# A hybrid trunk kernel: convolution and state mixer on rows of (8 tokens, 16 channels) instead of (4 tokens, 32 channels)

## The chip, the cores and the metric

The kernel runs on the eight cores of one Trainium2 chip, one batch element to a core, with no traffic between cores. The metric is the device time of one execution in microseconds, that of the slowest core. Engines are called as in the profile: PE (TensorE matmul), PEld (its weight loads), DVE (VectorE), ACT (ScalarE), POOL (GpSimd), SP (SyncE, which here only issues DMAs). Kernel lines are written L254 and so on; a helper that records an instruction gives its own line to all of them, so that groups are told apart by their tiles.

## The reference

Two layers on x of shape (8, 2048, 1024), then a last RMSNorm. In each layer the normalised input is projected to the inputs of three mixers and of three gates; the mixers' outputs are projected back, gated, summed and projected again; a SwiGLU feed-forward follows.

```python
def hybrid_layer(...):
    h = rms_norm(x, norm1)
    z = h @ w_in                       # 5120 columns: u_a 512 | v_b 1024 | u_c 512 | gates 3 x 1024
    gates = sigmoid(z[..., o3:] + b_gate).reshape(bsz, seq, 3, 1024)
    y_a = s5_mixer(u_a, ...) @ ssm_w_proj      # 32 groups of 16 channels, 64 complex states each
    y_b = conv_module(v_b, ...) @ ...          # GLU, 31-tap causal depthwise conv, LayerNorm, SiLU
    y_c = pool_mixer(u_c, ...)                 # causal means over 2, 4, 8, 16 tokens
    x = x + (gates[:, :, 0] * y_a + gates[:, :, 1] * y_b + gates[:, :, 2] * y_c) @ w_out
    h = rms_norm(x, norm2)
    return x + (silu(h @ w_gate) * (h @ w_up)) @ w_down
# s5_mixer: y = Re(C h) + D u with h a linear recurrence over tokens; g = gelu(y);
#           out = g * sigmoid(g @ w_glu + b_glu)
```

## The kernel before, in words

Activations lie with channels on the partitions. The 2048 tokens are cut into 256 chunks of 8. A *block* b (0 to 3) is a 512-column tile: two tokens of the 8, 256 chunks each (`H[:, b, kt]`). Before, block b holds tokens b and b + 4 of each chunk.

Everything is recorded into five streams (`pe`, `act`, `dve`, `pool`, `sp`) by small helpers (`tt`, `stt`, `actv`, `mm`, `dma`, `dmas`), and every engine runs its stream in the order in which the program wrote it. What the program text says next is what the engine does next, even if something later could already run. A record names the records it has to wait for. `dmas` (L265 to L273) issues several transfers that share one completion. Weights come as 512 KB tiles into six slots (`pump`, issued from POOL), in the order of `slot_order`. PSUM banks are handed out in turn (`bank`, four at once by `quad`); in the first part of the mixers only banks 4 to 7 are in turn, since 0 to 3 hold the state sums.

One layer runs in this order.

- `u_blk(b)`, `p_blk(b)`, `c_blk(b)`: input projections of the state mixer, the pooling mixer and the convolution, 8 matmuls per 128 channels. ACT (for `c_blk` DVE) writes the result into a staging tile `STG`, and `spread` copies it within SBUF into rows of (4 tokens, 32 channels): `UD`, `UC`, `HC`. Four (for `UC` eight) transfers a block, issued from SP, but for `UD` in layer 1 from ACT (`act if dst is UD and l else sp`).
- `st1(pt)`: per chunk, sums of 8 tokens into the 64 complex states (two matmuls of 128 rows each, weights `W1`). `scan(pt)`: the recurrence over the 256 chunks on DVE, written to `HPREV`. `st2(pt)`: the outputs within a chunk, weights `KM` for the inputs of the same chunk and `WC` for the state before it, in column tiles of 32. Then Gelu into `G`. All four `st2` stand after the scans.
- `conv(b)`: the 31 taps as nine matmuls of 128 x 32 for each of 4 x 4 channel groups and each block, four column tiles side by side. `ln_sum`, `ln_stat`, `ln_rs`, `ln_apply`, `ln_silu`: the LayerNorm over 512 channels, for each block by itself, so that block 0 can go all the way before block 3 has been convolved. `pool_edge`, `pool_sums(m)`: the pooling. `glu(b)`, `fold`.
- `merge(j, b)`: for 8 column tiles and 4 blocks three gates (8 matmuls each) and three projections (4 each), then `w_out`, the feed-forward (`up`, `down`) and the norm of the next layer.

The matrices of the state mixer (`W1`, `WC`, `K`) are worked out on the chip from the parameters by the generator `gens(l, begin)` (`powers`, `in_mats`, `out_mats`, `inside`): for layer 0 at the start, among the projections, for layer 1 during layer 0's feed-forward.

In the middle of the layer the program text reads, before:

```python
        st2(0); ln_sum(0); st2(1); ln_sum(1); pool_edge(); pool_sums(0); pool_sums(1)
        ln_stat(0); pool_sums(2); ln_stat(1); ln_rs(0); ln_rs(1); ln_apply(0)
        st2(2); pool_sums(3); st2(3); ln_apply(1); conv(2); ln_sum(2)
        glu(0); glu(1); conv(3); ln_sum(3); fold_scale(); glu(2); glu(3); fold(...)
        ln_stat(2); ln_stat(3); ln_silu(0); ln_silu(1); merge(0, 0, ...)
```

Of the kernel before, what the change touches and what calls it, by code (L numbers as in the profile page):

```python
# [5 lines left out]
F32 = mybir.dt.float32  # L6
# [6 lines left out]
NL = 2  # L13
# [81 lines left out]
def build_program():  # L95
# [10 lines left out]
    d_pt = din("ptaps", [128, NPT, 32])  # L106
    d_wgrp = din("wgrp", [NL, 128, 4, 128])
# [3 lines left out]
    s_w1 = nc.dram_tensor("w1_mid", [128, 16, 2, 2, 128], BF16, kind="Internal").ap()  # L111
    s_k = nc.dram_tensor("k_mid", [128, 16, 2, 128], BF16, kind="Internal").ap()
# [17 lines left out]
    def at(name, shape, dt, off):  # L130
# [5 lines left out]
    ONESH = at("onesh", [128], BF16, o_const + 1728)  # L136
    ONESF = at("onesf", [128], F32, o_const + 1984)
# [14 lines left out]
    UD = at("ud", [16, 2, 256], BF16, o_ra)  # L152
# [11 lines left out]
    HPREV = at("hprev", [16, 2, 256], BF16, o_x)  # L164
    TAB = [at("tab%d" % i, [2, 4, 256], F32, o_x + 16384 + 8192 * i) for i in range(2)]
    YB = at("yb", [4, 2048], BF16, o_x + 16384)
    KM = at("km", [16, 2, 128], BF16, o_x + 32768)
    WPR = at("wpr", [4, 1024], BF16, o_x + 32768)
    TG = [at("tg%d" % i, [512], F32, o_x + 40960 + 2048 * i) for i in range(3)]
    LT = [at("lt0", [2, 512], F32, o_x + 40960), at("lt1", [2, 512], F32, o_x + 47104)]  # L170
    WGRF = at("wgrf", [4, 128], F32, o_x + 45056)
    TMP = at("tmp", [4, 4, 256], F32, o_x + 47104)
    CSQ = [at("csq%d" % i, [4, 512], BF16, o_x + 51200 + 4096 * i) for i in range(2)]
# [3 lines left out]
    EDGE = at("edge", [4, 4, 2, 2], F32, o_x + 63488 + 1792)  # L177
# [27 lines left out]
    BPS = [[at("bp%d" % i, [2, 4, 8, 32], BF16, o_rc + 8192 + 4096 * i) for i in range(2)],  # L205
           [at("bp2", [2, 4, 8, 32], BF16, o_rb)] * 2]
    W1ST = at("w1st", [4, 2, 2, 128], BF16, o_rb + 4096)
    KSTS = [[at("kst%d" % i, [4, 2, 128], BF16, o_x + 2048 * i) for i in range(4)],
            [at("kst1_%d" % i, [4, 2, 128], BF16, o_rb + 8192 + 2048 * i) for i in range(2)] * 2]
# [76 lines left out]
    def quad():  # L286

        k = min((k for k in (0, 4) if k in turn["from"]), key=lambda k: max(turn["at"][k:k + 4]))
# [28 lines left out]
    def give_back(n, tok):  # L317
# [10 lines left out]
    t_c = [mset(dve, ONESB[:, :], 1.0 / 1024.0), mset(dve, ONESH[:, :], 1.0 / 512.0),  # L328
           mset(dve, ONESF[:, :], 1.0 / 512.0), mset(dve, EPSC[:, 0:1], 1e-6), mset(dve, EPSC[:, 1:2], TWO_PI / 4.0)]
    t_onesb, t_onesh, t_onesf, t_eps, t_hpi = t_c  # L330
# [53 lines left out]
    def gens(l, begin):  # L384
# [7 lines left out]
        zero = [mset(pool, BPS[l][0][:, :], 0.0, begin)] * 2 if l else [mset(pool, BPS[l][i][:, :], 0.0) for i in range(2)]  # L392
# [115 lines left out]
        w1_free, wc = [None, None], [None] * 4  # L508
        out["w1"], out["k"], out["w1p"] = [], [], []
        k_all = out["k_all"] = []  # L510

        def wc_after():
            return begin if l else [bp_free[0], bp_free[1], sq_free["s"][0], rs_free["s"][0]]

        def out_mats(pt):
# [7 lines left out]
            for ri, (D, x, y, op) in enumerate(((A, cr, ci, ALU.add), (C, ci, cr, ALU.subtract))):  # L523
# [5 lines left out]
                if l:  # L529
                    yield  # L530
# [1098 lines left out]
```

How the kernel before makes its waits and increments, by code:

```python
    def replay(s, e):  # L1471
        seen = {}
        def wait(t):
            if t.dsem is None and t.stream is s and s is pe:
                return
            sem = t.dsem.sem if t.dsem is not None else esem[t.stream.name]
            key = id(t.dsem) if t.dsem is not None else t.stream.name
            if seen.get(key, 0) < t.val:
                seen[key] = t.val
                e.wait_ge(sem, t.val)
        for fn, waits, tok in s.items:
            for t in sorted(waits, key=lambda t: -t.val):
                wait(t)
            ins = fn(e)
            if tok.dsem is not None:
                ins.then_inc(tok.dsem.sem, 16)
            elif tok.used:
                ins.then_inc(esem[s.name], 1)
        if s is sp:
            for t in final:
                wait(t)
```

## Time and profile before

| what | value |
|---|---|
| time, three runs | 2069.91 us median, 2069.27 to 2070.36 |
| profiled execution, span of the slowest core (core 5) | 2067.5 us (cores: 2063.7 to 2067.5) |
| PE busy | 1983.7 us, 96% of the span |
| DVE, ACT, POOL busy | 1005.5, 675.9, 87.2 us |
| chain that ended last | PE 92%, DVE 3%, ACT 3% |
| mean granted TensorE clock | 0.988 to 0.993 of full speed |

No time of its own is kept for the profiled execution beside its span; the three runs lie 1.8 to 2.9 us above that span, the median 2.4 us.

A page gives busy time, share and count for each engine; a group row gives line, engine, operation, out<-in and shapes, then busy time and the mean duration of one, and the idle time ahead of the group with what ended it. Busy time counts overlapping matmuls once. A timeline row gives start and length of a run of like instructions, in us from the span's start, and in brackets the idle time before it.

### The profile page before, as it was taken

What the parts mean: (1) busy time and instruction counts of PE and PEld (TensorE: products, weight loads), DVE (VectorE), ACT (ScalarE), POOL (GpSimd) and SP (SyncE); (2) the same over time, 40 slices, a digit from 0 to 9 for tenths busy, and PEclk for the clock granted to TensorE, in tenths of its full rate; (3) what the DMA queues carried; (4) which work ended last, traced back from release to release, by engine and by line L of the source; (5) the groups of instructions that cost most, each with busy time, mean ns of one, the idle gap of its engine ahead of it and who ended that gap; (6) DMA issues with size and microseconds to landing.
All of it is one profiled execution on the core that took longest, in us unless ns stands there. A gap on an engine that the chain in (4) does not pass through costs nothing.

```text
span 2067.5 us, 31143 instructions; the slowest of 8 cores (2063.7 to 2067.5 us)
## 1 busy us (share of the span) xinstructions
PE 1983.7 (96%) x11536; PEld 918.4 (44%) x11536; DVE 1005.5 (49%) x1480; ACT 675.9 (33%) x1122; POOL 87.2 (4%) x164
## 2 busy tenths in 40 slices
PE   3799899999999999999999989999999999999996
PEld 1344544444444444444444454444444444444443
DVE  6789654444454444433353885444446223233235
ACT  6633672222333203115242258322224110101123
POOL 1001000000000000000000000000000000000000
PEclk9899999999999999999999999999999999999998
DMA  9537242212422213135378645312252220413103
GB/s 238 123 67 141 51 102 41 41 21 41 143 52 52 62 23 70 26 67 99 86 199 163 140 86 79 81 23 41 39 145 42 41 41 1 72 31 51 31 11 163
DMA packets 57235, 156.31 MB, mean 76 GB/s; under 512 B 6016, under 2 KB 26880, under 8 KB 54528
## 3 DMA queue, kind: packets, MB, share of 16 engines
q0 software_dynamic: 22032, 79.14, 23.6%
q1 hardware_dynamic: 32176, 72.03, 11.7%
q10 hardware_dynamic: 2880, 3.15, 0.6%
q8 instruction: 96, 1.57, 0.3%
q14 instruction: 51, 0.42, 0.1%
HBM read 193.58 MB, written 25.17 MB: 106 GB/s over the span
## 4 chain that ended last, share of the span: by engine, by line
PE 92%; DVE 3%; ACT 3%; issue 2%; DMA 0%; DVEq 0%; ACTq 0%; POOLq 0%
PE ps L254 92%; ACT sq_s L243 1%; DVE h L232 0%; DVE gt L224 0%; ACT po L243 0%; DMA slot<-wts 0%; ACT ph L243 0%; DVE idx L228 0%; DVE cv L224 0%; ACT yb L243 0%; DVE x L232 0%; ACT rs_s L243 0%; ACT g L243 0%; DVE acce L232 0%; DVE kst L232 0%
## 5 line engine op out<-in xcount | busy, mean ns | idle before, releaser
L254 PE MATMUL ps<-h,slot 128*128 128x512 bf16 x5376 | 1203.9, 380 | 8.0 <-DVE h L232 6.6
L254 PEld LDWEIGHTS ps<-h,slot 128*128 128x128 bf16 x5376 | 525.8, 98 | 642.2 <-issue 18.3
L224 DVE TENSOR_TENSOR actb<-ps,sgf 128x512 bf16<-128x512 f32 x176 | 121.5, 692 | 419.2 <-PE ps L254 407.0
L254 PE MATMUL ps<-actb,slot 128*128 128x512 bf16 x1408 | 305.9, 379 | 0.0
L243 ACT ACTIVATE sgf<-ps 128x512 f32<-128x512 f32 x176 | 105.1, 597 | 594.2 <-PE ps L254 585.1
L232 DVE SCALAR_TENSOR_TENSOR acc<-gt,ps 128x512 f32<-128x512 f32 x180 | 123.5, 688 | 238.7 <-PE ps L254 233.8
L243 ACT ACTIVATE gt<-ps,hb 128x512 f32<-128x512 f32 x192 | 130.7, 686 | 330.7 <-PE ps L254 330.7
L254 PEld LDWEIGHTS ps<-actb,slot 128*128 128x128 bf16 x1408 | 137.6, 98 | 165.9 <-issue 0.2
L224 DVE TENSOR_TENSOR x<-ps,x 128x512 f32<-128x512 f32 x192 | 130.3, 690 | 134.9 <-PE ps L254 134.9
L261 POOL DMA_DIRECT2D slot<-wts x150 | 79.3, 532 | 1816.5 <-PE ps L254 1778.5
L254 PE MATMUL ps<-mg,slot 128*128 128x512 bf16 x512 | 115.0, 386 | 5.6 <-DVE mg L232 5.6
L243 ACT ACTIVATE sq_rb<-x 128x512 bf16<-128x512 f32 x128 | 77.4, 627 | 118.6 <-DVE x L232 62.9
L254 PE MATMUL ps<-g,slot 128*128 128x512 bf16 x384 | 94.0, 379 | 0.0
L232 DVE SCALAR_TENSOR_TENSOR h<-x,cols_s,rs_rb 128x512 bf16<-128x512 f32 x96 | 64.7, 746 | 45.2 <-ACT rs_rb L243 45.2
L254 PEld LDWEIGHTS ps<-mg,slot 128*128 128x128 bf16 x512 | 50.8, 99 | 68.8 <-issue 10.6
L254 PE MATMUL ps<-yb,slot 128*128 128x512 bf16 x256 | 65.7, 379 | 2.3 <-DVE acce L232 2.3
L254 PE MATMUL ps<-po,wpr 128*128 128x512 bf16 x256 | 65.7, 379 | 0.0
L254 PE MATMUL ps<-hc,slot 128*32 128x512 bf16 x1152 | 63.7, 379 | 0.0
L232 DVE SCALAR_TENSOR_TENSOR x<-ps,x 128x512 f32<-128x512 f32 x64 | 41.8, 685 | 35.2 <-PE ps L254 35.2
L254 PEld LDWEIGHTS ps<-g,slot 128*128 128x128 bf16 x384 | 37.3, 98 | 46.1 <-issue 1.7
L243 ACT ACTIVATE stg<-ps 128x512 bf16<-128x512 f32 x64 | 36.9, 594 | 50.1 <-PE ps L254 43.6
L243 ACT ACT_TABLE_LOAD x32 | 41.1, 1283 | 35.3 <-PE ps L254 29.3
(130 smaller groups left out, 1195.8 us busy)
## 6 DMA issues: line engine op xcount, KB each, us to landing
slot<-wts POOLq DMA_DIRECT2D x150, 512.0 KB, 6.7
x<-xT SPq DMA_DIRECT2D x16, 512.0 KB, 17.6
x<-xT SPq DMA_DIRECT2D x4, 2048.0 KB, 16.3
x_mid<-x SPq DMA_DIRECT2D x4, 2048.0 KB, 8.2
x<-x_mid SPq DMA_DIRECT2D x4, 2048.0 KB, 17.5
outT<-x SPq DMA_DIRECT2D x4, 2048.0 KB, 6.4
uc<-stg SPq DMA_DIRECT2D x64, 64.0 KB, 7.0
hc<-stg SPq DMA_DIRECT2D x32, 128.0 KB, 2.8
```

The lines of the kernel that those rows point to most:

```text
L224: return (eng or dve).put(lambda e: e.tensor_tensor(out=out, in0=a, in1=b, op=op), after)
L232: return dve.put(lambda e: e.scalar_tensor_tensor(out=out, in0=a, scalar=s, in1=b, op0=op0, op1=op1), after)
L243: return act.put(lambda e: e.activation(out=out, in_=a, func=func, **kw), after)
L254: ins = e.matmul(out, lhsT=a, rhs=b, start=start and i == 0, stop=stop and i == n - 1, **kw)
L261: eng.put(lambda e: e.dma_start(out=out, in_=in_), list(after) + [d.tok], tok)
```

## The change

Rows become (8 tokens, 16 channels), so that the eight tokens of a chunk and one state-mixer group of 16 channels fill the 128 partitions.

- Block b now holds tokens 2b and 2b + 1 (`pack`, `unpack` on the host; `RATIO`, `UP`, `EDGE` follow).
- `conv_by(i)`: 32 groups of 16 channels, five full 128 x 128 matmuls of 256 columns each; `HC` has the taps' five row offsets, and the weights take ten slots in place of nine. Loop i is over channels (8 groups), no longer over tokens.
- `st1`: one matmul for each group, writing 64 of the 128 partitions, in place of two that sum. `st2`: for each group one full matmul with `KM` and two of 64 rows with `WC`; `st2(0)` to `st2(2)` now stand inside the scan that follows (at its step 5), `st2(3)` after the first pooling. `HPREV` shrinks to one buffer `HP` for a quarter, free when `st2` has read it.
- `gens`: no zero halves, so `powers` and `out_mats` write their result in one DVE instruction, `in_mats` has half the matmuls, and `inside` is 32 small matmuls in one bank. `K` goes to DRAM and is loaded back shifted into `KM` by eight transfers.
- `carry` replaces `spread` for `UD` and `HC`: sixteen transfers a block (for each of two tokens and each of eight channel groups 16 partitions x 4 x 256), from SP, for `UD` in layer 1 from ACT as before. `UC` keeps eight.
- `bring_back`: the outputs of `st2` (`GS`) and of the convolution's SiLU are rows of (8 tokens, 16 channels) and go back to channels on partitions through DRAM: eight transfers out, a wait, one transfer in, all on SP.
- The LayerNorm's sums run over 512 channels that are now spread over the four `conv` loops: `ln_stat(i)` adds up in one pair of banks over i = 0 to 3, and mean and variance are there only after the fourth. All `ln_sum` and `ln_stat` stand after the poolings. `merge` waits for all four returned pieces of `YB`.

```diff
-        def spread(b, k, dst, toks):
+        def carry(eng, b, k, dst, toks):
+            pairs = []
+            for h in range(2):
+                to = dst(16 * (2 * b + h)).rearrange("p (m q) c -> p m q c", q=8)
+                pairs += [(to[:, :, q], STG[k][16 * q:16 * q + 16, :, 256 * h:256 * h + 256]) for q in range(8)]
+            t = dmas(eng, pairs, d_stg[k], toks)
...
+        def bring_back(mid, i, src, dst, after, dst_after, k):
+            rows = mid.rearrange("(g c) (t x) -> c g t x", c=16, t=8)
+            t = dmas(sp, [(rows[:, 8 * i:8 * i + 8, t], src[16 * t:16 * t + 16]) for t in range(8)], d_back[k], after)
+            return t, dma(sp, dst, mid[128 * i:128 * i + 128], d_back[k + 1], [t] + dst_after)
...
-            S["ud"].append(spread(b, k, UD, te + S["ra_free"]))
+            S["ud"].append(carry(act if l else sp, b, k, lambda r: UD[r:r + 16], te + S["ra_free"]))
...
-                    t = mm(ps[:, q4, ri * 256:ri * 256 + 256], [(W1[:, q, h, ri], UD[:, q, h]) for h in range(2)], ...)
+                    for j in range(2):
+                        r = slice(64 * j, 64 * j + 64)
+                        t = mm(ps[r, q4, ri * 256:ri * 256 + 256], [(W1[:, q, ri, r], UD[:, 2 * q + j])], ..., tp=(0, 64 * j))
...
         def st2(pt):
+            for i in range(2):
+                for j in range(4):
+                    g = 8 * pt + 4 * i + j
+                    t = mm(ps[:, bs[j], 256 * i:256 * i + 256], [(KM[:, g], UD[:, g])], ..., stop=False)
+                for ri in range(2):
+                    for j in range(4):
+                        r = slice(64 * (g % 2), 64 * (g % 2) + 64)
+                        t = mm(ps[:, bs[j], 256 * i + 1:256 * i + 256], [(WC[r, g // 2, ri, 1:9], HP[r, ..., ri, 0:255])],
+                               [], tp=(64 * (g % 2), 0), start=False, stop=ri == 1)
...
+            tw, tr = bring_back(s_g, pt, GS, G[:, pt], te, [], 0)
...
         def conv_by(i):
+            for k in range(4):
+                for e in range(2):
+                    g = 8 * i + 2 * k + e
+                    for a in range(5):
+                        t = mm(ps[:, bk, 256 * e:256 * e + 256], [(w[...128 columns], HC[:, g, 4 - a:260 - a])], ...)
...
+        for i in range(3):
+            for _ in conv_by(i):
+                step(sc, 2)
         while S["sums"] < 4:
             step(sc)
+        for _ in conv_by(3):
+            step(sc, 2)
         drain(sc)
-        st2(0)
-        ln_sum(0)
...
         pool_edge()
         pool_sums(0)
+        st2(3)
+        for m in range(1, 4):
+            pool_sums(m)
+        for i in range(4):
+            ln_sum(i)
+            ln_stat(i)
+        fold_scale()
         ln_apply(0)
+        glu(0)
+        ln_silu(0)
+        ln_apply(1)
+        glu(1)
+        ln_silu(1)
+        ln_apply(2)
+        glu(2)
+        ln_silu(2)
+        ln_apply(3)
+        glu(3)
+        fold([slot(l, "wpc", h) for h in range(2)])
+        ln_silu(3)
```

ACT at the start of layer 1, `u_blk(0)` and `u_blk(1)` (`rs_rb` is the norm of block 3, `stg` the staging tile, `ud` the rows of the state mixer). Before:

```order
L243 ACTIVATE stg_109<-ps 128x512 x4
L270 DMA ud<-stg_109 32x4x512 x4
L243 ACTIVATE rs_rb_119<-ps,epsc 128x512
L243 ACTIVATE rs_rb_119<-rs_rb_119 128x512
L243 ACTIVATE stg_110<-ps 128x512 x4
L270 DMA ud<-stg_110 32x4x512 x4
```

Now:

```order
L249 ACTIVATE stg_114<-ps 128x512 x4
L276 DMA ud<-stg_114 16x4x256 x16
L249 ACTIVATE rs_rb_124<-ps,epsc 128x512
L249 ACTIVATE rs_rb_124<-rs_rb_124 128x512
L249 ACTIVATE stg_115<-ps 128x512 x4
L276 DMA ud<-stg_115 16x4x256 x16
```

The order is the same; between the evictions of one block and those of the next ACT issues 16 transfers in place of 4.

DVE from the end of the scans on, layer 0 (`la`, `lt`, `ls`, `csq`: sums and squares for the LayerNorm; `edge`, `po`: one pooling). Before:

```order
L224 TENSOR_TENSOR hprev<-tmp 128x4x256
L224 TENSOR_TENSOR la<-cv_68 128x1024
L224 TENSOR_TENSOR lt_87<-la 128x512
L224 TENSOR_TENSOR csq_91<-cv_68 128x2048
L224 TENSOR_TENSOR la<-cv_69 128x1024
L224 TENSOR_TENSOR lt_88<-la 128x512
L224 TENSOR_TENSOR csq_92<-cv_69 128x2048
L224 TENSOR_TENSOR edge<-edge,up 128x16
```

Now, from the last of the four poolings on:

```order
L230 TENSOR_TENSOR edge<-edge,up 128x16
L230 TENSOR_TENSOR edge<-edge,cols_s 128x16
L230 TENSOR_TENSOR po<-edge,up 128x8x2
L230 TENSOR_TENSOR la<-cv_69 128x1024
L230 TENSOR_TENSOR ls_86<-la 128x512
L230 TENSOR_TENSOR csq_96<-cv_69 128x2048
L230 TENSOR_TENSOR la<-cv_70 128x1024
L230 TENSOR_TENSOR ls_87<-la 128x512
L230 TENSOR_TENSOR csq_97<-cv_70 128x2048
```

The sums of the first two pieces stood ahead of the poolings and now stand behind the last of them.

DVE a little later, the normalisation (`cv`) and the gated units of the state mixer (`g`), now:

```order
L230 TENSOR_TENSOR rv<-ps,rv 128x256
L230 TENSOR_TENSOR cv_69<-cv_69,mu 128x2048
L230 TENSOR_TENSOR cv_69<-cv_69,rv 128x2048
L238 SCALAR_TENSOR_TENSOR g<-ps,g 128x512 x4
L230 TENSOR_TENSOR cv_70<-cv_70,mu 128x2048
L230 TENSOR_TENSOR cv_70<-cv_70,rv 128x2048
L238 SCALAR_TENSOR_TENSOR g<-ps,g 128x512 x4
L230 TENSOR_TENSOR cv_71<-cv_71,mu 128x2048
L230 TENSOR_TENSOR cv_71<-cv_71,rv 128x2048
L238 SCALAR_TENSOR_TENSOR g<-ps,g 128x512 x4
L230 TENSOR_TENSOR cv_72<-cv_72,mu 128x2048
L230 TENSOR_TENSOR cv_72<-cv_72,rv 128x2048
```

Before, the eight passes over `cv` were spread from the third pooling to the second `merge`; now they stand in one run, each pair ahead of the four `g` of one block.

## Rows read from the trace of the kernel before

**Rows 1.** Page, part 1: busy time of each engine.

```profile
PE 1983.7 (96%) x11536; PEld 918.4 (44%) x11536; DVE 1005.5 (49%) x1480; ACT 675.9 (33%) x1122; POOL 87.2 (4%) x164
```

**Rows 2.** Timeline of PE, layer 0: start, length, tiles, count.

```profile
100.86 3.15 PE L254 MATMUL ps<-ud,w 128*128 128x256 bf16 x16 [4.47 <-ACT stg L243]
...
123.81 27.79 PE L254 MATMUL ps<-h,slot 128*128 128x512 bf16 x128
151.44 1.91 PE L254 MATMUL ps<-ud,w 128*128 128x256 bf16 x16
...
189.56 15.78 PE L254 MATMUL ps<-hc,slot 128*32 128x512 bf16 x288
...
238.40 0.30 PE L254 MATMUL ps<-ud,km 128*32 128x256 bf16 x4
...
241.45 7.99 PE L254 MATMUL ps<-hc,slot 128*32 128x512 bf16 x144
...
278.23 1.89 PE L254 MATMUL ps<-h,slot 128*128 128x512 bf16 x8
```

**Rows 3.** Timeline of PE, layer 1.

```profile
1074.22 38.15 PE L254 MATMUL ps<-h,slot 128*128 128x512 bf16 x176
1112.20 1.91 PE L254 MATMUL ps<-ud,w 128*128 128x256 bf16 x16
...
1272.33 1.89 PE L254 MATMUL ps<-h,slot 128*128 128x512 bf16 x8 [0.41 <-DMA slot<-wts]
```

**Rows 4.** Windows over layer 0's feed-forward, tile fbt, then tile bp.

```profile
560.00:1066.00 506.00, 4.96 (x176) 2.81 (x176) 1.69 (x4) 1.00 0.32 67
...
560.00:1066.00 506.00, 4.88 (x64) 4.18 (x64) 10.99 (x16) 1.82 (x1) 1.00 0.32 67
```

**Rows 5.** Issues of one line or tile: duration ns min/median/max.

```profile
L270 SPq DMA_DIRECT2D uc<-stg x64: 585/650/3263, 96.1 to 1193.8; - x64
...
L270 ACTq DMA_DIRECT2D ud<-stg x16: 592/617/1142, 1073.4 to 1097.8; - x16
...
L261 ACTq DMA_DIRECT2D k_mid<-kst x4: 326/326/363, 108.6 to 124.2; - x4
```

**Rows 6.** Timeline of ACT at the start of layer 1.

```profile
1073.43 3.18 ACTq L270 DMA_DIRECT2D ud<-stg  x4
...
1081.38 0.60 ACT L243 ACTIVATE stg<-ps 128x512 bf16<-128x512 f32 x1 [1.13 <-PE ps L254]
1082.06 2.66 ACTq L270 DMA_DIRECT2D ud<-stg  x4
```

**Rows 7.** Groups of ACT by shape: busy, mean ns of one.

```profile
L243 ACT ACTIVATE po<-ps 128x512 bf16<-128x512 f32 x32 | 16.5, 604 | 13.6 <-PE ps L254 13.6
...
L243 ACT ACTIVATE ph<-idx,st 128x256 f32<-128x256 f32 x24 | 10.7, 497 | 2.7 <-DMA tab_mid<-ph 1.8 <-DVE st L224 0.9
```

**Rows 8.** Groups of DVE by shape: busy, mean ns of one.

```profile
L224 DVE TENSOR_TENSOR cv<-cv,lt 128x2048 f32<-128x2048 f32 x16 | 36.4, 2288 | 4.6 <-ACT lt L243 3.6 <-DVE cv L224 0.7 <-ACT yb L243 0.3
...
L232 DVE SCALAR_TENSOR_TENSOR g<-ps,g 128x512 bf16<-128x512 f32 x32 | 19.8, 683 | 7.6 <-ACT ps L243 7.5
...
L224 DVE TENSOR_TENSOR la<-cv 128x1024 f32<-128x1024 f32 x8 | 9.8, 1224 | 17.1 <-ACT cv L243 16.7 <-DVE hprev L224 0.3
...
L224 DVE TENSOR_TENSOR csq<-cv 128x2048 bf16<-128x2048 f32 x4 | 9.1, 2284 | 0.0
...
L224 DVE TENSOR_TENSOR lt<-la 128x512 f32<-128x512 f32 x8 | 5.5, 692 | 1.0 <-DVE la L224 0.3
```

**Rows 9.** DMA issues: KB each, median us to landing.

```profile
km<-k_mid SPq DMA_DIRECT2D x4, 512.0 KB, 5.9
...
k_mid<-kst SPq DMA_DIRECT2D x4, 256.0 KB, 3.1
```

**Rows 10.** Windows, layer 0: PE, PEld, DVE, ACT, POOL busy, granted clock, DMA.

```profile
124.00:190.00 66.00, 66.00 (x328) 31.34 (x330) 57.23 (x70) 22.80 (x43) 2.64 (x5) 1.00 0.43 82
...
218.00:224.00 6.00, 5.51 (x43) 2.05 (x44) 3.00 (x5) 2.77 (x7) 0.00 (x0) 0.50 0.01 3
```

More of the change, by code:

```diff
@@ L286, in quad @@
     def quad():
-        k = min((k for k in (0, 4) if k in turn["from"]), key=lambda k: max(turn["at"][k:k + 4]))
+        k = min((k for k in (0, 4) if all(k + i in turn["from"] for i in range(4))), key=lambda k: max(turn["at"][k:k + 4]))
         turn["gen"] += 1
@@ L507, in gens, with early @@
         d_w1, d_k = d_gen[2], d_gen[3]
[L508 to L513, printed above, removed]
+        w1_free, wc = [[], []], [None] * 4
+        out["w1"], out["w1p"] = [], []
+        def early():
+            return begin if l else [sq_free["s"][0], rs_free["s"][0]]
         def out_mats(pt):
@@ L626, in gens @@
         yield from out_mats(3)
-        yield from inside(0)
-        yield from inside(1)
-        yield from inside(2)
-        yield from inside(3)
-        out["wc"] = [wc[3][-1]]
+        yield from inside()
         out["re"] = [free[0], free[1], free[2], out["kpe"], wc[3][-1]]
@@ L635, in gens @@
             yield from rot(0, 8)
-        out["end"] = (t_ld[5] + t_ld[6] + t_ld[7] if l else []) + out["w1"] + out["k"]
+        out["end"] = (t_ld[5] + t_ld[6] + t_ld[7] if l else []) + out["w1"] + out["re"]
     def step(g, n=1):
@@ new lines, in ln_stat @@
+        def ln_stat(i):
+            if i == 0:
+                S["lnb"] = bank(), bank()
+                turn["from"] = [k for k in range(8) if k not in S["lnb"]]
+            k, kq = S["lnb"]
+            t = mm(ps[:, k, 0:256], [(EF[:, :], LS[i % 2][:, 256 * e:256 * e + 256]) for e in range(2)],
+                   [S["la"][i], bank_free[k] if i == 0 else None, t_ef], start=i == 0, stop=i == 3)
+            S["ls_free"][i % 2] = [t]
+            t = mm(ps[:, kq, 0:256], [(EB[:, :], CSQ[i % 2][:, r]) for r in range(8)], S["sq"][i] + [t_eb, bank_free[kq] if i == 0 else None],
+                   start=i == 0, stop=i == 3)
+            S["csq_free"][i % 2] = [t]
+            if i < 3:
+                return
+            te = actv(MU[:, :], ps[:, k, 0:256], AF.Identity, [t, S["tmp_free"]])
+            tv = tt(RV[:, :], MU[:, :], MU[:, :], ALU.mult, [te])
+            tv = tt(RV[:, :], ps[:, kq, 0:256], RV[:, :], ALU.subtract, [tv, t])
+            bank_free[k] = te
+            bank_free[kq] = tv
+            turn["from"] = list(range(8))
+            tv = actv(RV[:, :], RV[:, :], AF.Ln, [tv, t_eps], bias=EPSC[:, 0:1], scale=1.0)
+            S["rv"] = actv(RV[:, :], RV[:, :], AF.Exp, [tv], scale=-0.5)
+            S["mu"] = te
@@ L1104, in ssm @@
                         st1(pt + 1)
+                    if i == 5 and pt:
+                        st2(pt - 1)
                     if i > 3:
@@ L1158, in layer @@
             S["w1"] = out["w1p"]
-            lay["kst_free"] = S["stg_free"][0] + S["stg_free"][1]
-            def hp_free(pt):
-                while len(out["k_all"]) < min(4, 2 * pt + 2):
-                    step(g0)
-                return out["k"] if pt < 2 else S["stg_free"][pt + 2]
-            S["hp_free"] = hp_free
+            S["hp_free"], S["gs_free"] = S["stg_free"][0], S["stg_free"][1]
             for k, _ in enumerate(some_of(p_blk, (0, 1))):
```

495 lines of the change are left out of this document (222 added, 273 removed).

## The prediction

> **What bounds the kernel now.** I read the page first: PE is busy 96% of the span, the others half of it or less [rows 1], so time is PE work plus the few gaps in it. Then the timeline of PE, for where the mixers' matmuls lie: from the first state sums to the first `merge` layer 0 takes 278.23 - 100.86 = 177.4 us, layer 1 takes 1272.33 - 1112.20 = 160.1 us [rows 2, 3]. The change lies in these stretches, in the 38 us ahead of the second, and in the generator inside layer 0's feed-forward. Everything else (1,650 us of gates, merges and feed-forward) keeps its instructions. Last I read DVE's, ACT's and the DMA queues' rows, because the change takes work from PE and gives the others waits; what they cost is the whole question.
>
> **PE work that goes.** The convolution took 15.78 + 7.99 + 7.99 (the fourth loop is like the third) = 31.8 us a layer [rows 2]. Now it is 160 matmuls of 128 x 128 over 256 columns. The state sums show that form: 16 in 1.91 us, about 0.11 each once the overlap at the end is left out [rows 2]; so 17.6 us, 14 less. One `st2` took 241.45 - 238.40 = 3.05 us [rows 2]. It becomes 8 full matmuls and 16 of 64 rows: 1.8 us if two halves run side by side, 2.6 if not. No row shows row halves; the nearest is the convolution in four column tiles, 288 in 15.78 us, 0.055 each, a quarter of what one of 512 columns costs alone (27.79/128 = 0.217), so column tiles do run side by side [rows 2]. I take 2.0, for 4 us less a layer. The Trainium skill (TensorEngine Tiling (Array Packing), Key Properties) says that tiles work independently but that a change of tiling mode drains the engine, which `st2` now does four times a quarter; no row here prices a drain, and by it I would be at 2.6. The state sums fall from 7 to 3.5 us if column halves overlap, and stay at 7 otherwise.
>
> In the feed-forward of layer 0 the generator's 176 + 64 matmuls took 4.96 + 4.88 us with PE otherwise full [rows 4]; now 32 small ones (0.4 to 1.8 us) and 32: **6 us less**, on the path.
>
> **From the first state sums to the last pooling, after.** PE's own work, layer 0: 336 projection matmuls (16 chains of 16 in `c_blk`, two and a half pooling blocks of 32) x 0.217 = 72.9; state sums 3.5; four `st2` 8; convolution 17.6; poolings with the waits for their evictions 16. For the last: between the second and third convolution loop stand 241.45 - 205.3 = 36 us, of which 12.2 are `st2`, and the rest poolings, two LayerNorm statistics and waits. Sum **118 us**. Layer 1 has the same less two chains; I use 118 for both, plus or minus 5 (DVE's scans are slower than PE here at times and can hold the last `st2`, which stands between the poolings).
>
> **The tail, from the last pooling to the first merge.** Before, the LayerNorm of a block was done under the next block's convolution. Now its sums stand on DVE behind the last pooling, and nothing but `glu` and `fold` is left for PE. DVE and ACT work one after the other: four evictions at 0.52 and the edges, 3 us [rows 7]. Sums: two pieces at 1.22 + 0.69 + 2.28, two at 1.22 + 0.69 (their squares are ACT's), 12.2 and gaps: 13 [rows 8]. Last statistic on PE 2. Mean, variance, Ln, Exp on 256 columns, five or six steps of 0.5: 3 [rows 7]. Four times two passes of 2.29 and four `g` of 0.62: 28 [rows 8]. Eviction of the last `fold` and SiLU of the last piece, 8 of 256 columns at 0.45: 4.5 [rows 7]. Then the return: eight issues at 0.62 = 5 [rows 5]; landing 3.1, as the write of 256 KB to DRAM; reading 512 KB back 0.3 + 5.9 [rows 9]; together 14. Sum 68 us until `YB` is there. PE needs it 20 matmuls after `merge` has begun (4.3 us), so `merge` starts in effect 64 us after the last pooling, while PE has some 27 us of work in it: statistics 7, `glu` 14, `fold` 2, the 4.3. The rest, about **40 us a layer**, PE stands.
>
> The clock adds to that. After a stretch in which PE was half idle the granted clock was 0.50 from 218 to 224 us, against 1.00 in the projections; 2.4 GHz had become 1.2 [rows 10]. That window of 6 us did 3 us of work. I add 3 us a layer, for a `merge` that starts slow: tail **67**.
>
> **The copies within SBUF.** They move as many bytes; what grows is the count. One issue occupies its queue 0.59 to 0.65 us, the same for 128 and for 64 KB [rows 5]; I take 0.62, with no discount for 32 KB. The lower end is the 0.33 of a plain store to DRAM, the upper end 0.85, between the median and the longest, 3.26 [rows 5].
>
> In layer 1 ACT itself issues the state mixer's copies, between the evictions that free PE's four banks: 3.18 and 2.66 us for four [rows 6]. Sixteen take 9.9, with four evictions at 0.52, 12.0 us a block, where PE needs 32 x 0.217 = 6.9. Twelve more issues a block are 4 x 7.4 = 29.8 us; ACT was idle before for about 6.9 - 2.7 - 2.1 = 2.1 a block, 8.4 in all. So the first state sums of layer 1 come **21 us later** (2 at 0.33, 35 at 0.85). Behind the waiting PE queue the projections of the pooling mixer and all that follows; nothing covers it.
>
> The Trainium skill (DMA: Bandwidth & Descriptors, Issuing engines are not separate DMA queues) says that the time to initiate a DMA is usually small beside the DMA itself, and that this is all a second queue saves. By that rule ACT's issues would cost little, and the sum would lose 21 us and the return's 5 twice. The rows speak otherwise for transfers as small as these: 0.62 us for each issue [rows 5] against 3.1 to landing for a whole 256 KB [rows 9].
>
> In layer 0 SP issues them. It has 64 in place of 16 ahead of the first state sums, but these waited for ACT's generator work before [rows 2], which shrinks. I take no change there, -5 to +10. From there to the last pooling SP issues some 107 transfers (64 for `HC`, 16 for `UC`, 27 of returns), 66 of 118 us: hidden at 0.62. The ten weight tiles and the 256-byte rows of `KM` I cost at nothing: projections of tens of us lie ahead of their use.
>
> **The sum.** After, both layers need 118 + 67 = 185 us from state sums to `merge`. Layer 0: 185 - 177.4 = +7.6. Layer 1: 185 - 160.1 = +25, and +21 ahead of it. Generator -6.4. Together +47 on the span of 2067.5: 2114.5; the runs' median lies 2.4 above that span, so **2117 us**.
>
> **Rivals.**
> - *Issuing is cheap.* The price of issuing 32 KB falls well under 0.33. Layer 1 starts on time (-21), each return is 5 shorter: 2086. For it: the page's rule, named above. Against it: never under 0.585 for copies of 64 and of 128 KB alike [rows 5]. 13%.
> - *SP becomes the bound.* At 0.85 and more SP's 107 issues and its three waits (each read of a return waits on SP for its write, and queues the next block's copies behind it) fill the 118 us; staging tiles come free late and ACT stands at their eviction. Layer 1 starts 35 late, 10 us more in each middle: 2117 + 14 + 20 = 2151, up to 2165. For it: the 3.26 us issue [rows 5]. 12%.
> - *The tail is hidden, and the kernel is faster.* What PE lost comes back whole only if the chain from last pooling to `YB` fits under PE's 27 us of statistics, `glu` and `fold`: then a layer takes 118 + 23 = 141: -36 in layer 0, -19 + 21 in layer 1, -6 for the generator, so 2067.5 - 40 + 2.4 = 2030. The sign turns where the tail is 44 in place of 67. Against it: DVE's passes alone are 12 + 28 = 40 us, in an order that nothing can change [rows 8]. 8%.
>
> **How the numbers follow.** Forecast 67% at 2117. Price 0.33 gives -19 and -2.3 twice, 2093; without the clock's 6 and with the poolings 5 shorter a layer, 2077. At the other end 0.85 adds 14 + 4, halves that do not overlap 6.5 a layer: 2148. Range 2077 to 2150: it leaves out the hidden tail and the far end of SP's case. A run of this kernel tells 0.2% (4 us) from no change. Faster by more 10% (hidden tail, and a little of cheap issuing with a short tail), within 5%, slower 85%.
>
> **What would show it.** Right: 16 ACT issues of 0.6 us ahead of each eviction group in layer 1, and PE waiting there for ACT; PE idle after the last pooling with DVE's `la` and `csq` running, then a wait of some 14 us at the first `yb` matmul whose releaser is a DMA; granted clock 0.5 around it; convolution near 18 us. Wrong: ACT issues under 0.3 us; or `yb` landing within 45 us of the last pooling; or PE waiting at `hc` or `stg` for SP's transfers in the middle.

## The result, and the profile after

The changed kernel takes 2184.5 us (median of 4 runs, 2179.7 to 2185.7) against 2069.7 us (2069.3 to 2070.4) before: ratio 1.055, 95% interval [1.053, 1.056]. It is slower, as forecast, but by 115 us where I had 47. Executions in which the cores of one die show a lower granted clock than those of the other, and take longer for it, are left out of the figures below. The profiled execution has a span of 2182.3 us.

The page of the profile after, parts 1 and 4 (busy time; the chain that ended last, by engine):

```profile
PE 1969.2 (90%) x9696; PEld 908.8 (42%) x9696; DVE 974.9 (45%) x1426; ACT 636.4 (29%) x1092; POOL 84.1 (4%) x164
PE 80%; DMA 6%; SPq 5%; ACT 4%; issue 2%; ACTq 2%; DVE 2%; DVEq 0%
```

PE's busy time fell by 14.5 us against [rows 1], though by the forecast's terms 50 us of matmuls went (28.4 of convolution, 8 of `st2`, 7 of state sums, 6.4 of generator): other work took longer (the 5376 matmuls on `h` 1221.3 us in place of 1203.9, by part 5 of the two pages). The span grew by 115 us, so PE stands about 129 us more. The timeline of PE says where; layer 0 first, then layer 1 (start, length, tiles, in brackets the idle time before and what ended it):

```profile
100.51 1.92 PE L260 MATMUL ps<-ud,w 128*64 128x256 bf16 x16 [0.69 <-DMA ud<-stg]
...
242.83 9.43 PE L260 MATMUL ps<-uc,pt 128*32 128x512 bf16 x120 [13.33 <-ACT gs L249]
...
324.54 1.86 PE L260 MATMUL ps<-yb,slot 128*128 128x512 bf16 x4 [17.90 <-DMA yb<-y_mid]
...
1108.85 5.34 PE L260 MATMUL ps<-h,slot 128*128 128x512 bf16 x24
1119.71 11.67 PE L260 MATMUL ps<-h,slot 128*128 128x512 bf16 x40 [5.52 <-ACT rs_rb L249]
1135.96 8.66 PE L260 MATMUL ps<-h,slot 128*128 128x512 bf16 x32 [4.58 <-ACT stg L249]
1148.41 8.75 PE L260 MATMUL ps<-h,slot 128*128 128x512 bf16 x32 [3.79 <-ACT stg L249]
1160.75 13.35 PE L260 MATMUL ps<-h,slot 128*128 128x512 bf16 x48 [3.59 <-ACT stg L249]
1174.04 1.06 PE L260 MATMUL ps<-ud,w 128*64 128x256 bf16 x16
...
1254.70 1.35 PE L260 MATMUL ps<-ud,km 128*128 128x256 bf16 x3 [8.58 <-ACT stg L249]
...
1283.12 5.92 PE L260 MATMUL ps<-hc,slot 128*128 128x256 bf16 x40 [8.61 <-ACT gs L249]
1297.71 7.13 PE L260 MATMUL ps<-hc,slot 128*128 128x256 bf16 x40 [8.68 <-ACT cv L249]
...
1311.91 6.68 PE L260 MATMUL ps<-uc,pt 128*32 128x512 bf16 x120 [0.32 <-ACT gs L249]
...
1390.33 1.86 PE L260 MATMUL ps<-yb,slot 128*128 128x512 bf16 x4 [16.23 <-DMA yb<-y_mid]
```

These rows answer to [rows 2, 3]. From the first state sums to the end of the poolings layer 0 takes 252.3 - 100.5 = 151.8 us and layer 1 1318.6 - 1174.0 = 144.6, where I had 118 for each. The tails are near the forecast: `merge` starts in effect 4.3 us ahead of its first `yb` matmul, 68 and 67 us after the poolings. Layer 1's start is 27 us late beside a forecast of 21: from the first row of its projections (1108.85, before 1074.22 [rows 3]) to the state sums it takes 65.2 us in place of 38.0.

The waits for `gs`, `stg` and `cv` are new. ACT's timeline shows what ACT itself waited for there:

```profile
240.62 2.06 ACT L249 ACTIVATE gs<-ps 128x512 bf16<-128x512 f32 x4 [12.96 <-DMA g_mid<-gs]
...
1108.11 10.66 ACTq L276 DMA_DIRECT2D ud<-stg  x16
1118.88 0.69 ACT L249 ACTIVATE rs_rb<-ps,epsc 128x512 f32<-128x512 f32 x1 [10.90 <-DMA ud<-stg]
...
1253.96 1.57 ACT L249 ACTIVATE stg<-ps 128x512 bf16<-128x512 f32 x3 [12.44 <-DMA hc<-stg]
...
1282.27 2.06 ACT L249 ACTIVATE gs<-ps 128x512 bf16<-128x512 f32 x4 [9.80 <-DMA g_mid<-gs]
1296.73 3.03 ACT L249 ACTIVATE cv<-ps,lnc_s 128x256 f32<-128x256 f32 x8 [12.40 <-DMA uc<-stg]
```

At 1108 us ACT issues sixteen copies, and its next instruction comes 10.9 us later (layer 1's start). The four other waits are for transfers that still hold a tile ACT has to write: `GS`, of which there is one, a staging tile, or a staging tile whose memory a piece of `CV` takes over. SP's timeline shows how late the write of layer 0's third quarter was; the read behind it waits for its landing:

```profile
205.71 5.80 SPq L276 DMA_DIRECT2D g_mid<-gs  x8
240.60 0.34 SPq L267 DMA_DIRECT2D g<-g_mid  x1
242.77 5.14 SPq L276 DMA_DIRECT2D g_mid<-gs  x8
249.71 0.34 SPq L267 DMA_DIRECT2D g<-g_mid  x1
```

Issued by 211.5, landed at 240.6: 29 us, where I had put 3.1 from [rows 9]. What the DMA engines did meanwhile stands in the DMA view of 190 to 245 us; the convolution lies there in both kernels. First the kernel before (queue: packets, MB, share of 16 engines; issues: count, KB, median us to landing):

```profile
q0 software_dynamic: 810, 2.92, 31.1%
...
slot<-wts POOLq DMA_DIRECT2D x6, 512.0 KB, 8.0
```

The same after:

```profile
q0 software_dynamic: 1728, 6.29, 71.1%
...
slot<-wts POOLq DMA_DIRECT2D x12, 512.0 KB, 13.2
...
g_mid<-gs SPq DMA_DIRECT2D x12, 64.0 KB, 14.8
```

Twelve weight tiles are loaded in place of six, for two reasons. The shorter convolution gives its tiles back about twice as fast: from 205 to 214 us POOL issues one every 1.4 to 1.8 us, where before it issued one about every 3.5 us from 190 to 204. And all four of its loops now stand ahead of the poolings, where the third began at 241.45 [rows 2]; so six of the twelve are already tiles for what follows it (`glu`'s, the fold's two, the first three of `merge`). q0, the weights' queue, takes 71% of the engines. In the windows view the whole DMA share from 205 to 241 us is 0.25 before and 0.98 after; before, the engines were as full only from 190 to 205 us (1.02).

### The profile page after: what moved, and what is told of

It reads as the page before. It is cut to its first block, busy times and chain, and to the rows that moved or that the text cites. A ratio compares the mean times of both kernels' runs of the same rounds, so it can differ in the third digit from the quotient of the medians.

```text
span 2182.3 us, 27634 instructions; the slowest of 8 cores (2162.9 to 2182.3 us)
## 1 busy us (share of the span) xinstructions
PE 1969.2 (90%) x9696; PEld 908.8 (42%) x9696; DVE 974.9 (45%) x1426; ACT 636.4 (29%) x1092; POOL 84.1 (4%) x164
## 4 chain that ended last, share of the span: by engine, by line
PE 80%; DMA 6%; SPq 5%; ACT 4%; issue 2%; ACTq 2%; DVE 2%; DVEq 0%
PE ps L260 80%; SPq L276 5%; DMA g_mid<-gs 3%; ACTq L276 2%; DMA y_mid<-csq 2%; ACT csq L249 1%; ACT sq_s L249 1%; DVE la L230 0%; ACT L249 0%; DMA yb<-y_mid 0%; DMA uc<-stg 0%; ACT stg L249 0%; ACT gs L249 0%; ACT po L249 0%; DVE ls L230 0%
## 5 line engine op out<-in xcount | busy, mean ns | idle before, releaser
L260 PE MATMUL ps<-h,slot 128*128 128x512 bf16 x5376 | 1221.3, 384 | 30.5 <-ACT stg L249 12.0
L260 PE MATMUL ps<-g,slot 128*128 128x512 bf16 x384 | 98.9, 393 | 9.2 <-DVE g L238 9.2
L260 PE MATMUL ps<-hc,slot 128*128 128x256 bf16 x320 | 42.1, 297 | 23.3 <-ACT gs L249 10.7
L260 PEld LDWEIGHTS ps<-g,slot 128*128 128x128 bf16 x384 | 38.5, 101 | 58.7 <-issue 17.6
L238 DVE SCALAR_TENSOR_TENSOR stg<-tg,ps 128x512 bf16<-128x512 f32 x32 | 22.0, 688 | 79.9 <-ACT tg L249 74.5
```

Of the source, the lines that this page charges most:

```text
L238: return dve.put(lambda e: e.scalar_tensor_tensor(out=out, in0=a, scalar=s, in1=b, op0=op0, op1=op1), after)
L260: ins = e.matmul(out, lhsT=a, rhs=b, start=start and i == 0, stop=stop and i == n - 1, **kw)
```

## The experiments

Theory A: in the convolution's stretch the weight tiles fill the DMA engines, so the returns (and copies) land late, hold their tiles, and ACT and PE stand behind them. Theory B: it is the number of issues on SP, whatever the engines do. Layer 1's start is a question of its own (ACT's issues), and so is the tail. Times below are ratios to the kernel before, times 2069.7, and gains are differences of ratios (the changed kernel's is 1.0548). The diffs show the lines that matter, not all of an edit.

**One weight tile for the convolution.**

```diff
-    c, cd = [("c", m) for m in range(4)], [("cd", i) for i in range(10)]
+    c, cd = [("c", m) for m in range(4)], [("cd", 0)]
...
-                        w = S["cd"][n // 16][1]
+                        w = S["cd"][0][1]
```

> One 512 KB weight tile serves all 160 matmuls of the convolution in place of ten (leaves out: nine of the ten sets of taps, so the convolution's values are not the reference's; the matmuls, their sizes and the copies stay). Theory A, late returns: the weight tiles fill the DMA engines (share 0.94 from 190 to 245 us), the state mixer's returns to DRAM land there after 15 to 29 us in place of 3, and the gelu that waits for its tile holds ACT and then PE. Then without nine tiles the g_mid writes land in 3 to 6 us, the waits of 13 and 9 us for ACT's gelu go, also the 3.9 us a layer of waits for the tiles, and the time falls by 30 to 55 us, to 2130 to 2155. Theory B, issue count: SP's 16 issues a block at 0.6 us hold the staging tiles and the returns whatever the DMA engines do. Then the waits for ACT's gelu, stg and cv stay and the time falls by the tiles' own 8 us at most, to 2176 or more.

Ratio 1.0378 [1.0355, 1.0402], 2148 us: 35 us are gone, within A's range and beyond B's. SP's copies and returns are as many as they were. The timeline of PE, layer 0's last poolings and two places of layer 1:

```profile
227.91 6.69 PE L260 MATMUL ps<-uc,pt 128*32 128x512 bf16 x120 [0.32 <-ACT gs L249]
...
1238.76 1.35 PE L260 MATMUL ps<-ud,km 128*128 128x256 bf16 x3 [9.39 <-ACT stg L249]
...
1261.28 8.92 PE L260 MATMUL ps<-hc,slot 128*128 128x256 bf16 x80 [0.84 <-ACT gs L249]
```

The waits of 13.3, 8.6 (`gs`) and 8.7 us (`cv`) are gone; 8.6 at `stg` stays (9.4). It lies ahead of the convolution, and there this run takes no load away: by the order of the loads POOL issues four tiles from 1206 to 1218 us, the one of the convolution, `glu`'s and the fold's two, where the changed kernel issues the convolution's first four from 1223 to 1235; the DMA share is 0.95 from 1209 to 1225 us. The view of tile `g_mid` gives the landings, here with one tile:

```profile
DMA to landing us min/median/max: 2.0/2.3/10.7
```

and in the changed kernel:

```profile
DMA to landing us min/median/max: 2.0/3.6/29.7
```

The DMA share from 205 to 241 us is 0.44. For the waits at `gs` and `cv` theory A holds and B falls; no run here takes the weight tiles away around the wait at `stg`, so its cause is not shown.

**Reads of G issued later**, so that SP does not stand at them.

```diff
-            tw, tr = bring_back(s_g, pt, GS, G[:, pt].rearrange("p b x -> p (b x)"), te, [], 0)
+            read_back()
+            rows = s_g.rearrange("(g c) (t x) -> c g t x", c=16, t=8)
+            tw = dmas(sp, [(rows[:, 8 * pt:8 * pt + 8, t], GS[16 * t:16 * t + 16]) for t in range(8)], d_back[0], te)
+            S["gs_free"], S["to_read"] = [tw], (pt, tw)
```

> The read of a G return is issued by SP just ahead of the next quarter's write (the last one after the poolings), no longer right behind its own write, so SP does not stand at a write's landing with copies queued behind it. Theory A as first told, with SP's standing as the way the delay spreads: layer 1's 21 us at g_mid(1), behind which the pooling block's copies and then ACT's cv and PE (8.7 us) wait, go: 8 to 15 us less, 2170 to 2177; the gelu waits for the one GS tile (13 and 9 us) stay. Theory B (issue count): SP's issues are as many, no change, within 4 us of 2184.5.

Ratio 1.0529 [1.0495, 1.0563], 2179 us: 4 us less, with an interval that reaches the changed kernel's. SP was free to issue the copies, and ACT waited for them nevertheless; its timeline in layer 1:

```profile
1294.56 3.04 ACT L249 ACTIVATE cv<-ps,lnc_s 128x256 f32<-128x256 f32 x8 [15.06 <-DMA uc<-stg]
```

The wait of PE at `stg` stayed too (8.6 us). So SP's standing at its reads of `G` was not how the delay spread. That was a part of my rival "SP becomes the bound", and in this stretch it falls; the reads of `YB` were not moved.

**A second tile for the last gelu.**

```diff
-    GS = at("gs", [8, 256], BF16, o_x + 4096)
+    GSS = [at("gs%d" % i, [8, 256], BF16, o) for i, o in enumerate((o_x + 4096, o_x + 40960))]
...
+            GS = GSS[pt // 3]
```

> The last quarter's gelu writes a second GS tile, so it does not wait for the third quarter's write to land. Theory A: layer 0's wait of 13 us of PE for ACT's gelu goes (the poolings start at once), layer 1's wait of 9 us, at the third quarter, stays: 10 to 14 us less, 2170 to 2175. Theory B: no change, within 4 us of 2184.5. A third reading, that PE only finds the lost time again later (scan or LayerNorm sums on DVE set the end): the wait goes from the trace and the time stays.

Ratio 1.0499 [1.0471, 1.0526], 2173 us: 10 us less, the size that A named, but not by its way. The timeline of PE in layer 0:

```profile
231.46 7.03 PE L260 MATMUL ps<-hc,slot 128*128 128x256 bf16 x40 [17.76 <-ACT cv L249]
...
245.61 6.84 PE L260 MATMUL ps<-uc,pt 128*32 128x512 bf16 x120 [0.32 <-ACT gs L249]
```

The wait for `gs` is gone and one of 17.8 us for `cv` stands in its place; this profile's layer 0 has its poolings only 1 us sooner after the state sums. ACT's wait there is for a copy of the pooling blocks (`uc`): some other transfer is now the late one. The gain is no one wait's: in the profile, 7.4 us shorter, it is made up of pieces of 1 to 3 us in every stretch, and its cause stays open.

**The last pooling block in another staging tile, the convolution's pieces in another order.**

```diff
-            k = (4, 5, 6, 3)[b]
+            k = (4, 5, 6, 4)[b]
...
-    CV = [at("cv%d" % i, [8, 256], F32, o) for i, o in enumerate((o_rb + 8192, o_x + 8192, o_x + 32768, o_rb))]
+    CV = [at("cv%d" % i, [8, 256], F32, o) for i, o in enumerate((o_rb + 8192, o_rb, o_x + 32768, o_x + 8192))]
```

> The last pooling block is staged in a tile whose copies have long landed, and the convolution's four pieces take their places in another order, so that neither ACT's eviction of that block waits for the gated branch's copies nor the third piece for the pooling block's copies. If late copies cost PE time only through the tiles that they hold, layer 1's waits for ACT's stg (8.6 us) and cv (8.7 us) go and the rest stays: 12 to 17 us less, 2167 to 2173. If the copies are themselves what the convolution needs, PE waits as long for HC by DMA: within 5 us of 2184.5. The wait for the one GS tile (13 and 9 us) stays in both.

The second piece now lies where the state sums' weights were, so the edit also lets the second and third piece wait for the last state sums, as only the fourth did. Ratio 1.0534 [1.0508, 1.0561]: no gain. The waits for `stg` and `cv` went, and PE waited in layer 1 for `gs` in their place:

```profile
1287.53 10.87 PE L260 MATMUL ps<-hc,slot 128*128 128x256 bf16 x80 [12.63 <-ACT gs L249]
```

The gain expected for the tiles alone did not come, but the rival's reason was not the right one either: `hc` by DMA cost only 3.3 us. The later start of the two pieces may have its share.

**Weight tiles behind the convolution's held back** until the third quarter's write has landed.

```diff
             l, i, what = loads[n]
+            if what[0] == "glu" and nx["held"]:
+                return
...
+            after += nx["behind"] if what[0] == "glu" else []
```

> The weight tiles that follow the convolution's (glu's, the fold's, the first of merge) are loaded only when the third quarter's G has landed in DRAM; the convolution's ten tiles load as they did. Theory A (weight tiles fill the DMA engines and the returns land late), in the form that the tiles loaded ahead of need are what the returns stand behind: the third G write of layer 0 lands in under 10 us in place of 29, the 13 us wait for ACT's gelu shrinks to 3 or less, layer 1's waits at gelu and at the convolution's eviction (8.6 and 8.7 us) halve: 15 to 25 us less, 2160 to 2170. The rival form, that the convolution's own tiles already fill the engines: the write still lands after 20 us, under 5 us gained, 2180 or more. Theory B (issue count): no change.

Ratio 1.0443 [1.0421, 1.0466], 2161 us: 22 us less with all the work left in. The longest landing of a `g_mid` write is 14.3 us in place of 29.7, and PE's rows read (layer 0, then layer 1):

```profile
236.62 6.77 PE L260 MATMUL ps<-uc,pt 128*32 128x512 bf16 x120 [0.32 <-ACT gs L249]
...
1279.96 6.75 PE L260 MATMUL ps<-hc,slot 128*128 128x256 bf16 x40 [4.98 <-ACT cv L249]
```

A good part of what stood in the returns' way was tiles loaded long before their use. From its first issue to its landing the third write of layer 0 took 17.6 us (207.2 to 224.8) in place of 34.9 (205.7 to 240.6). Not all is gone: layer 0 has a new wait of 5.7 us for `cv`, the convolution's own tiles load up to 210 us, and one of the eight issues took 6.7 us with the DMA share at 1.07. The wait at `stg` ahead of the convolution stays here as well (9.0 us); the load there is the same.

**Layer 1's copies on two queues.**

```diff
+            if eng is act:
+                for h, (q, d) in enumerate(((act, d_stg[k]), (sp, d_stg2[k]))):
+                    to = dst(16 * (2 * b + h)).rearrange("p (m q) c -> p m q c", q=8)
+                    ts2.append(dmas(q, [(to[:, :, q8], STG[k][16 * q8:16 * q8 + 16, :, 256 * h:256 * h + 256]) for q8 in range(8)], d, toks))
```

> In layer 1 eight of a block's sixteen copies of the state mixer's input are issued by ACT and eight by SP, in place of sixteen by ACT. If ACT's 16 issues at 0.6 us between evictions set layer 1's start (it came 27 us late), a block's 8 issues and 4 evictions take 7.0 us on ACT, about the 6.9 us that PE needs: layer 1's first state sums come 20 to 25 us earlier, 2160 to 2165. If the DMA engines or the landing set it (share 0.5 or more there), they come at most 8 us earlier: 2176 or more.

Ratio 1.0434 [1.0384, 1.0484], 2160 us: 24 less. Layer 1's first state sums come at 1150.44 in place of 1174.04, 23.6 us earlier, and PE's waits between its blocks are 0.2 to 1.2 us:

```profile
1139.99 10.52 PE L260 MATMUL ps<-h,slot 128*128 128x512 bf16 x48 [1.16 <-ACT stg L249]
1150.44 1.06 PE L260 MATMUL ps<-ud,w 128*64 128x256 bf16 x16
```

The DMA share there, 0.67 in the changed kernel and 0.87 from 1090 to 1150 us here, did not stand in the way. ACT's issues were the cost.

**LayerNorm sums early.**

```diff
+        for i in range(4):
+            ln_sum(i)
         pool_edge()
...
         for i in range(4):
-            ln_sum(i)
             ln_stat(i)
```

> The LayerNorm sums of all four pieces stand on DVE and ACT ahead of the poolings (four buffers for sums and squares in place of two), the statistics on PE behind the poolings as before. If the tail is the chain DVE sums, statistics, passes, return, as forecast (13 us of sums ahead of everything), the sums go under the 10 us of pooling and of the last quarter: 8 to 12 us less a layer, 2160 to 2168, and the 5.8 us waits of PE for DVE's sums go. If the return through DRAM alone set the tail, no change: within 4 us of 2184.5.

Ratio 1.0503 [1.0431, 1.0574], from two runs 22 us apart (2162.9 and 2184.6): the interval holds the changed kernel's 1.0548, so the times alone show no gain. In the trace the first `yb` matmul comes 60.1 and 59.1 us after the end of the poolings in place of 72.3 and 71.7, so 12 to 13 us are taken from each tail; from the first state sums of layer 1 to its first `yb` matmul 10 us remain of it (206.1 us in place of 216.3). That is the size that the chain of sums, statistics, passes and return would have.

**The whole tail**: sums early, two poolings and the first parts of two merges under DVE's passes and the return.

```diff
+        m0, m1 = merge_by(0, 0, ws, True), merge_by(0, 1, ws, True)
+        next(m0)
+        next(m1)
+        drain(m0)
+        drain(m1)
```

> As the run with the sums early, and besides: two of the four poolings stand on PE behind the statistics, under DVE's passes, and the first two merges do their gates and the products with G and PO before they need YB (64 matmuls of PE ahead of the first YB matmul in place of 20). If PE's standing in the tail is only want of work, each is worth its own time: 44 matmuls at 0.217 = 9.5 us a layer for the gates, some 4 for the poolings, 10 for the sums: 40 to 48 us less, 2136 to 2145. If ACT's queue (the last SiLU stands ahead of the gates' tanh) or the banks hold the gates back, half of the gates' part: 2145 to 2155.

Ratio 1.0324 [1.0306, 1.0343], 2137 us: 46 less, the first case. Layer 0's wait for `yb` fell from 17.9 to 2.0 us, layer 1's from 16.2 to 8.2:

```profile
306.10 1.89 PE L260 MATMUL ps<-yb,slot 128*128 128x512 bf16 x8 [1.99 <-DMA yb<-y_mid]
...
1353.43 3.34 PE L260 MATMUL ps<-yb,slot 128*128 128x512 bf16 x8 [8.22 <-DMA yb<-y_mid]
```

**Four causes together, then more.**

> All that these theories point to together: the copies of layer 1's input split between ACT and SP, a second tile for the last gelu, the weight tiles behind the convolution's held back, and the tail as in the run before. If the four causes are independent the gains add up: 24 + 12 to 20 + 45 = 80 to 90 us, 2095 to 2105, still slower than the kernel before. If one wait only takes another's place, under 60 us: 2125 or more.

Ratio 1.0224 [1.0145, 1.0302], 2116 us. Two runs lay at 2106 to 2108, just behind the 2095 to 2105 of independent gains, the profiled one at 2134; the interval (2100 to 2132 us) does not decide between the two readings.

The next kernel also issues G's reads late, gives the late gelu of each layer its own tile, takes the staging above, holds weights back in two steps, and starts three merges early:

> All edits that gained, together with this staging: the copies of layer 1's input on two queues, reads of G issued late, a second tile for one gelu of each layer, the weight tiles behind the convolution's held back in two steps, LayerNorm sums early, poolings and the fold under DVE's passes, two of the four glu products behind the last pass, and three merges begun before YB is there. From the last such sum (2106 on undisturbed runs): layer 1's waits of 9 and 10 us go (GS and staging), the fold's waits of 8 us a layer are covered, YB's 5 us waits are filled: 30 to 40 us, 2066 to 2076, level with the kernel before. If the gains overlap, or DVE's passes and the return are the whole tail whatever PE does: 2085 to 2100, still slower than before.

Ratio 1.0018 [1.0008, 1.0029], 2073 us. Layer 1's waits for `stg`, `gs` and `cv` are 0.5 to 2.4 us. That the staging order, which gained nothing alone, has its place here because `GS` no longer takes over the wait is argued and not shown: there is no run of this kernel without it. What is left of the tail is PE at banks that DVE's `g` products hold, so the last run put other PE work there:

> As the run with all edits, with PE's order in the tail changed once more: the first glu product stands ahead of the fold, and the last one behind the first parts of the first two merges, whose gates ACT takes ahead of the last SiLU. There PE stood 3.1 us at the fold, 6.5 to 8.2 us and 0.3 to 1.8 us at banks that DVE's glu products hold, in each layer. If PE finds other work there and YB (which lay ready some 4 us before its use) comes no later: 4 to 8 us less a layer, 2058 to 2066 in all, 0.2 to 0.5% faster than the kernel before. If DVE's passes and the return set the end again, YB is waited for in their place and under 3 us are gained: 2069 to 2074, no different from before.

Ratio 1.0006 [0.9996, 1.0016], 2071 us: no different from the kernel before, the second case by its time but not by its way: no wait for `yb` as long as 1 us is left, and PE stands at a bank that `g` holds, at another place.

```profile
278.68 5.78 PE L260 MATMUL ps<-h,slot 128*128 128x512 bf16 x16 [5.75 <-DVE g L238]
```

Nothing here beats the kernel before. PE is busy some 46 us less than there (1937.6 us on core 1, whose trace has all its matmuls) but stands 43 us more, and its granted clock is 0.981 to 0.985 against 0.988 to 0.993.

## Why the prediction was right in sign and off in size

- **The failed step: "from the first state sums to the last pooling, 118 us".** It missed 34 us in layer 0 and 27 in layer 1. Layer 0's 151.8 are 124.4 of PE busy and 27.4 idle. Idle: 13.3 for `gs` held by its write and 3.9 at late weight tiles, 17.2 for the full engines; 6.4 (three times 2.12) while four gelus free the banks after each `st2`, and 3.8 in small pieces, neither of which had a term. My own sign of being wrong, PE waiting at `stg` in the middle for SP's transfers, is among them in layer 1. Busy is 6.4 over the sum: the 336 projections took 77.2 us in place of 72.9 and the convolution 20.0 in place of 17.6, at a granted clock of 0.91. In layer 1 the three waits for `stg`, `gs` and `cv` sum to 25.9, about the 26.6 that are missing there; the 5.6 of its other idle time are covered by the two chains that it lacks and I had left in.
- **The sentence behind it: "the ten weight tiles ... I cost at nothing".** Projections do lie ahead of their use, but there are six slots for tiles, so at most the next six are loaded ahead; ten tiles in a convolution of 20 us are one every 2.0 us, nine in 32 were one every 3.5; and with its four loops in one run the six tiles behind them are asked for in the same stretch. They cost PE little themselves (3.9 us); they made the returns and copies that share the engines with them late (35 us came back with one tile, 22 with the tiles behind held back). I took each landing from rows of the kernel before [rows 9], where the engines had room (a DMA share of 0.55 from 108 to 125 us). For the wait at `stg` in layer 1 (8.6 us) this cause is not shown.
- **Layer 1's start: 27 in place of 21.** Sixteen issues took 10.1 to 11.0 us on ACT (forecast 9.9), and the price of one, 0.60 us, was right. What I left out is the clock: PE's four waits are 17.5 us, and its 152 projections took 42.4 us in place of the 33.4 that they take in the run with two queues, at a granted clock of 0.85 from 1107 to 1174 us.
- **The tail: near in number, in part by luck.** Up to the point where `merge` starts in effect the sum had 64 us; it took 68 and 67. The 3 us for the clock lie behind that point, and they came: in layer 0 the 16 matmuls from the first `yb` on took 6.3 us (324.54 to 330.80) where 0.216 each, as right behind them, make 3.5; the granted clock was 0.50 up to 328 us. Up to the last SiLU the chain is as summed, 54.0 and 54.2 us for 53.5. The return took 10.8 and 10.6 us in place of 14. Between them lies a wait without a term: the last SiLU (4.03 us from 302.19) ended at 306.2 us, but SP stood at the third piece's read until that piece's write had landed, and issued the fourth write only at 313.8 (layer 1: 6.9 us late). So two misses cancel in part; no run moves this read alone. PE's want of work is what I had said: the sums put ahead gave 10 us a layer, and 46 us came back in all when PE also had other work. SP's timeline in layer 0:

```profile
299.89 3.69 SPq L276 DMA_DIRECT2D y_mid<-csq  x8
313.34 0.34 SPq L267 DMA_DIRECT2D yb<-y_mid  x1
313.77 3.81 SPq L276 DMA_DIRECT2D y_mid<-csq  x8
320.06 0.34 SPq L267 DMA_DIRECT2D yb<-y_mid  x1
```

- **Right: the generator.** Its two groups took 0.64 and 3.09 us in the feed-forward, 6.1 us less than [rows 4] for 6.4 forecast. Right too: layer 0's start, 100.51 for 100.86.
- **Right: halves run side by side**, in rows and in columns: 16 state sums take 1.06 us, 8 row halves 0.61, and the starts of two halves lie 0.003 us apart. But each change between full and half matmuls has a price that I had at nothing. Four `km` matmuls take 0.54 us up to the next group, though inside a group they start 0.11 us apart. The single records show why: 0.20 us between the starts at a change (21 of the 24; at the three others the clock was lower), so about 0.09 us for each. A whole `st2` took 2.2 us (225.14 to 227.38) where I had 2.0. The Trainium skill says that a change of tiling mode drains the engine (TensorEngine Tiling (Array Packing), Key Properties). The trace agrees, with these 0.09 us.

```profile
141.47 0.61 PE L260 MATMUL ps<-hp,wc 64*128 64x255 bf16 x8
142.01 0.61 PE L260 MATMUL ps<-ud,km 128*128 128x256 bf16 x4
142.55 0.61 PE L260 MATMUL ps<-hp,wc 64*128 64x255 bf16 x8
```

- **The rivals.** *Issuing is cheap* falls: 0.585 us at least for 32 KB, and 24 us came back when half of layer 1's issues left ACT. The Trainium skill's statement that initiation is usually small beside the transfer (DMA: Bandwidth & Descriptors, Issuing engines are not separate DMA queues) does not hold for these copies: 0.59 us to issue one of `hc` beside 2.0 us in the median to its landing. *SP becomes the bound* named ACT standing at staging tiles, which is what one sees, but for the wrong reason: the price of an issue did not rise (0.59 us in the median), and taking SP's waits for `G` away gained 4 us, which the noise covers. In the tail it names a wait that is there: SP's wait for the third piece held the fourth for 7 us a layer. *The tail is hidden* could be brought about only by rewriting its order.

## What to carry to other kernels

When a stage is made shorter, work out again the rate at which it asks for its weights, and read the landings of all other transfers at that load; a landing measured where the DMA engines have room is a lower bound. Where every late transfer holds a tile that the next step needs, a second tile moves the wait to the next such tile; take the load away, or hold back what is fetched ahead of need. And where PE waits, charge the work behind the wait at the lower clock as well. Where one queue waits for a write before it issues the read behind it, the next write waits too.

## What the runs showed of the hardware

- A 64 KB transfer of a write of `G` landed 2.0 to 29.7 us after its issue in the changed kernel; the weights' queue took 71% of the DMA engines around the longest. With one weight tile (17%) the longest took 10.7 us, with tiles held back 14.3. The weight tiles alone do not fix it: with a second tile for the last gelu, and the same loads, the longest took 12.6.
- Single issues of these transfers took 0.30 us at least and 0.44 in the median; one took 6.7 us in the run that held weights back (at 211.7 us, with the DMA share at 1.07). The longest was 1.9 us after the change and 2.0 with one tile, so no rule by load comes out of it.
- Going from full 128-row matmuls to 64-row halves or back cost PE about 0.09 us each time (0.20 us between starts in place of 0.11).
- Four waits of 3.6 to 5.5 us went with a lower clock: the 152 projections around them took 42.4 us at a granted clock of 0.85 (1107 to 1174 us); in the run on two queues, with waits of at most 1.2 us, they took 33.4 at 1.00 (1090 to 1150 us).
